# The last output block in two column parts

## The diff under test

The last block of the last quarter, `down(15, 1)`, is replaced by `last_down(True)` for the first 130 columns (decode rows and tile 6) and `last_down(False)` for the last 128 (tile 7). The second part writes to another PSUM bank. Both parts go through the same 66 weight tiles. The endings of tile 6 and tile 9 move into the second part, the order of the endings becomes 6, 9, 7, and ScalarE squares each part before it copies it. For tile 7 the sums start after the square, and its last transpose after the copy. Tile 7 alone is stored in two halves.

```diff
-Z_ORDER = (0, 1, 2, 3, 8, 4, 5, 6, 7, 9)
+Z_ORDER = (0, 1, 2, 3, 8, 4, 5, 6, 9, 7)
+CUT = 2 + P
...
+            def last_down(first):
+
+                cols = slice(0, CUT) if first else slice(CUT, NQ)
+                out = bank[1][:, cols] if first else bank[0][:, 3 * P:4 * P]
+                pe.wait_ge(ev_s, 30) if first else pe.wait_ge(z_sd, 7)
+                for kg, (k0, kn) in enumerate(KG):
+                    u = DOWN + 6 * 15 + kg
+                    if first and kg == 2:
+                        pe.wait_ge(ev_s, 31)
+                        pe.wait_ge(acc_s, 28)
+                        z_sums(4)
+                        z_sums(5).then_inc(z_pe, 1)
+                        pe.wait_ge(z_sd, 5)
+                        z_tile(4)
+                    elif first and kg == 5:
+                        z_tile(5)
+                    elif not first and kg == 2:
+                        pe.wait_ge(ev_s, 32)
+                        z_turns(6, (7,))
+                        z_sums(6).then_inc(z_pe, 1)
+                        z_bank_free(7)
+                        z_turns(7, range(7))
+                    elif not first and kg == 4:
+                        pe.wait_ge(acc_s, 32)
+                        pe.wait_ge(z_sd, 8)
+                        z_sums(9)
+                        z_tile(9)
+                    hi, lo, xh, xl = slot(u, 0), slot(u, 1), a_high_of(3, kg), a_low_of(3, kg)
+                    for k in range(kn):
+                        mm(out, hi[:, k, :], xh[:, k, cols], start=(kg == 0 and k == 0), stop=False)
+                        mm(out, hi[:, k, :], xl[:, k, cols], start=False, stop=False)
+                        ins = mm(out, lo[:, k, :], xh[:, k, cols], start=False, stop=(k0 + k == NF - 1))
+                ins.then_inc(pe_ev, 1)
...
-                down(n, 1)
-            pe.wait_ge(ev_s, 32)
-            for t in (6, 7):
-                z_turns(t, (7,))
-            z_sums(6)
+                if n < 15:
+                    down(n, 1)
+            last_down(True)
+            last_down(False)
+            pe.wait_ge(ev_s, 33)
+            pe.wait_ge(z_sd, 9)
             z_sums(7).then_inc(z_pe, 1)
-            pe.wait_ge(z_sd, 7)
-            pe.wait_ge(acc_s, 32)
-            z_sums(9)
-            z_tile(9)
+            pe.wait_ge(ev_s, 34)
+            z_turns(7, (7,)).then_inc(z_pe, 1)
...
+            def last_out(first):
+                cols = slice(0, CUT) if first else slice(CUT, NQ)
+                src = bank[1][:, cols] if first else bank[0][:, 3 * P:4 * P]
+                act.wait_ge(pe_ev, EVENTS + 12 * 15 + (7 if first else 8))
+                if first:
+                    act.wait_ge(acc_s, 28)
+                square = fn(sq[1][:, cols], src, ACT.Square)
+                if not first:
+                    square.then_inc(ev_s, 1)
+                fn(zq[3][:, 7, cols], src, ACT.Copy, scale=gpost[:, 7:8]).then_inc(ev_s, 1)
...
-            copy_out(15, 1)
-            for t in (6, 7, 9):
-                z_root(t)
+            last_out(True)
+            z_root(6)
+            z_root(9)
+            last_out(False)
+            z_root(7)
...
-            for t in (4, 5, 6, 7, 9):
+            for t in (4, 5, 6, 9, 7):
                 z_final(t)
```

More of the change, by code:

```diff
@@ L96 @@
 SUMMED = before(NJ, 2, 7)
-Z_ORDER = (0, 1, 2, 3, 8, 4, 5, 6, 7, 9)
-Z_SUMMED = {0: 1, 1: 1, 2: 1, 3: 1, 8: 1, 4: 7, 5: 7, 6: 10, 7: 10, 9: 11}
-Z_TURNED = {0: 2, 1: 3, 2: 4, 3: 5, 8: 6, 4: 8, 5: 9, 6: 10, 7: 10, 9: 11}
+Z_ORDER = (0, 1, 2, 3, 8, 4, 5, 6, 9, 7)
+Z_SUMMED = {0: 1, 1: 1, 2: 1, 3: 1, 8: 1, 4: 7, 5: 7, 6: 10, 9: 11, 7: 12}
+Z_TURNED = {0: 2, 1: 3, 2: 4, 3: 5, 8: 6, 4: 8, 5: 9, 6: 10, 9: 11, 7: 13}
+CUT = 2 + P
 def job_of(q):
@@ L539, in z_sum @@
         def z_sum(t):
-            ps = half[1][0] if t in (0, 1, 2, 3, 8) else bank[1] if t in (6, 7) else bank[0]
+            ps = half[1][0] if t in (0, 1, 2, 3, 8) else bank[1] if t in (6, 7, 9) else bank[0]
             n = Z_ORDER.index(t)
@@ L762, in _ @@
                 sp.dma_start(z_x(t), x1_rows(t)).then_inc(x_in[t], 16)
-            z_store(4)
-            z_store(5)
-            for t in (6, 7):
[L766 to L771, removed]
+            for t in (4, 5, 6, 9):
+                z_store(t)
+            for a in range(2):
+                sp.wait_ge(z_s, 2 * Z_ORDER.index(7) + a + 1)
+                sp.dma_start(yp[7][:, 512 * a:512 * a + 512], z_x(7)[:, 512 * a:512 * a + 512]).then_inc(z_out, 16)
+            sp.wait_ge(z_out, 176)
             sp.wait_ge(kv_d, 16 * 52)
@@ L1337, in down @@
                         z_turns(6, range(7))
[L1338 to L1349, removed]
                     if c == 0:
```

## The program it belongs to

```python
D_MODEL, SEQ, DEC_BATCH, D_FF = 1024, 1024, 8, 2816

def _rmsnorm(x, g):
    y = x * lax.rsqrt(jnp.mean(x * x, axis=-1, keepdims=True) + EPS)
    return y * g

def _layer(x, ...):
    ...
    h = _rmsnorm(x, g_fp)
    f = (jax.nn.silu(h @ w_g) * (h @ w_u)) @ w_d
    x = x + _rmsnorm(f, g_fq)
    return x, rows, vs
```

## The kernel as it stood

| what | value |
|---|---|
| time, median of 3 | 1509.16 us (1507.65 to 1509.18) |
| the profiled execution's own time | 1510.78 us |
| its span | 1508.7 us |
| mean granted clock of TensorE | 0.994 of full speed |
| TensorE matmul busy | 1484.0 us, 98% |
| VectorE, ScalarE, GpSimd busy | 732.6, 595.7, 214.5 us |
| share of TensorE in the chain that ended last | 92% |
| down-projection matmuls (L1357, L1358, L1359) | 3 x 704, 128x128 weights, 258 columns |

### One profiled run, no edit

The page is one execution under the profiler, slowest core; times in us unless marked ns, Lnnn a source line. Parts: engine busy times, 40 slices in busy tenths (PEclk is TensorE's granted clock), DMA queues, the critical chain, the costliest instruction groups (busy, mean ns, idle before and its releaser), DMA issues.

```text
span 1508.7 us, 26632 instructions
## 1 busy us (share of the span) xinstructions
PE 1484.0 (98%) x11001; PEld 1437.7 (95%) x11001; DVE 732.6 (49%) x1328; ACT 595.7 (39%) x1183; POOL 214.5 (14%) x225
## 2 busy tenths in 40 slices
PE   7999999999999999999999999999999999999998
PEld 7999999999999999997789999999999999999997
DVE  6104551342213447575677757655755583225323
ACT  6215543453124532246585333333333363235322
POOL 1000000000000026150002324222422210002000
PEclk9999999999999999999999999999999999999999
DMA  5111103011112026135653222232222484346341
GB/s 197 48 50 43 43 30 102 29 29 43 42 43 83 27 95 195 57 98 170 207 148 119 71 85 92 71 99 85 88 89 85 137 261 112 105 111 203 110 143 57
DMA packets 186665, 147.09 MB, mean 97 GB/s; under 512 B 7002, under 2 KB 168802, under 8 KB 186548
## 3 DMA queue, kind: packets, MB, share of 16 engines
q1 hardware_dynamic: 182656, 133.31, 29.3%
q0 software_dynamic: 2720, 7.89, 1.7%
q10 hardware_dynamic: 1172, 4.23, 0.7%
HBM read 121.84 MB, written 23.58 MB: 96 GB/s over the span
## 4 chain that ended last, share of the span: by engine, by line
PE 92%; DVE 4%; ACT 1%; DMA 1%; issue 1%; DVEq 0%; ACTq 0%
PE bank L787 9%; PE bank L789 9%; PE bank L788 9%; PE bank L1357 6%; PE bank L1358 6%; PE bank L1359 6%; PE bankC L787 3%; PE bankC L789 3%; PE bankC L788 3%; PE psAB L1285 3%; PE bank L1285 3%; PE psAB L1287 3%; PE psAB L1286 3%; PE bank L1286 3%; PE bank L1287 3%; PE psT L783 3%
## 5 line engine op out<-in xcount | busy, mean ns | idle before, releaser
L787 PE MATMUL bank<-h_hi,w_hi 128*128 128x344 f32 x752 | 249.2, 331 | 3.1 <-DVE h_lo L2001 3.0
L789 PE MATMUL bank<-h_hi,w_lo 128*128 128x344 f32 x752 | 241.2, 321 | 0.0
L788 PE MATMUL bank<-h_lo,w_hi 128*128 128x344 f32 x752 | 241.0, 321 | 0.0
L1357 PE MATMUL bank<-a_hi,s_hi 128*128 128x258 f32 x704 | 200.9, 285 | 2.5 <-DVE a_lo L2500 2.3
L1358 PE MATMUL bank<-a_lo,s_hi 128*128 128x258 f32 x704 | 199.5, 283 | 0.0
L1359 PE MATMUL bank<-a_hi,s_lo 128*128 128x258 f32 x704 | 199.4, 283 | 0.0
L1988 DVE TENSOR_TENSOR w_lo<-w_raw,w_hi 128x1024 fp32r<-128x1024 f32 x71 | 87.6, 1234 | 204.8 <-ACT w_hi L1398 142.9
L787 PEld LDWEIGHTS bank<-h_hi,w_hi 128*128 128x128 f32 x752 | 142.5, 190 | 7.5 <-POOL w_lo L2663 3.2
L788 PEld LDWEIGHTS bank<-h_lo,w_hi 128*128 128x128 f32 x752 | 142.3, 189 | 0.0
L789 PEld LDWEIGHTS bank<-h_hi,w_lo 128*128 128x128 f32 x752 | 142.2, 189 | 0.0
L1357 PEld LDWEIGHTS bank<-a_hi,s_hi 128*128 128x128 f32 x704 | 133.7, 190 | 2.9 <-issue 2.8
(11 more groups left out here) (527 smaller groups left out, 3671.0 us busy)
## 6 DMA issues: line engine op xcount, KB each, us to landing
rawd<-in_w_down SPq DMA_DIRECT2D x32, 704.0 KB, 6.6
w_raw<-in_w_in SPq DMA_DIRECT2D x42, 512.0 KB, 4.0
raw<-in_w_gate SPq DMA_DIRECT2D x26, 512.0 KB, 4.0
raw<-in_w_up SPq DMA_DIRECT2D x26, 512.0 KB, 5.3
w_raw<-in_w_out SPq DMA_DIRECT2D x24, 512.0 KB, 3.7
a_raw<-a_rows SPq DMA_DIRECT2D x20, 516.0 KB, 6.4
a_rows<-ab SPq DMA_DIRECT2D x18, 516.0 KB, 2.7
xin<-in_x_prompt SPq DMA_DIRECT2D x8, 512.0 KB, 7.6
```

The source lines that it names most:

```text
L787: mm(out[:, 0:TG], w_hi[par][:, ws], hi[:, k, tgc[tg]], start=first, stop=False)
L788: mm(out[:, 0:TG], w_hi[par][:, ws], lo[:, k, tgc[tg]], start=False, stop=False)
L789: return mm(out[:, 0:TG], w_lo[par][:, ws], hi[:, k, tgc[tg]], start=False, stop=last)
L1357: mm(out, hi[:, k, :], xh[:, k, :], start=(kg == 0 and k == 0), stop=False)
```

## Timing with the edit

The kernel needs nearly the same time, 0.29% more.

| | before | after |
|---|---|---|
| time, median | 1509.16 us (7 runs, 1507.36 to 1509.40) | 1513.37 us (7 runs, 1512.22 to 1514.15) |
| ratio to before, 95% interval | | 1.0029 [1.0020, 1.0039] |
| span of the profiled execution | 1508.7 us | 1510.1 us |
| first matmul of the whole down-projection | 1233.4 us | 1230.1 us |
| from there to the end of the span | 275.3 us | 280.0 us |

The kernel became 4.2 us slower. The two profiled spans differ by 1.4 us only, because this execution of the changed kernel reached the down-projection 3.3 us earlier, ahead of anything that the change touches. The profiled execution of the kernel before had a mean granted clock of 0.994 against 0.997; between 600 and 640 us, for one, it was 0.96 against 1.00.

What follows compares the result with a forecast made beforehand. The prediction took TensorE to bound the kernel: 6.6 us for doubled matmuls plus 1.5 of moved work less 3.4 of shorter tail made it 4.7 us slower, so 1514 us, range 1508 to 1529.

Steps and rivals of the forecast that it cites:

- one-column sums: Float32 matmuls in this kernel that stream nothing: 0.11 us each is weight load; narrow float32r was assumed bound the same way.
- The work that moved ahead of the last matmul: On TensorE, tile 6's last transpose and sums and the decode tile's sums and eight transposes add about 1.5 us.
- the split: In the last output block, 132 narrow matmuls take 14.5 us where 66 took 7.9 us, adding 6.6 us.
- The shorter tail: After the last matmul only tile 7 is left to finish: 5.8 us instead of 9.2, 3.4 us saved.
- The worse case: Last block: narrow float32r falls to plain float32's rate, 132 matmuls take 29 us, time about 1528; three chances in ten.
- The way to the other side: Last block: narrow matmuls take 0.06 us with the load hidden, time 1507.3 us; chance of faster 0.06.

## Afterwards

### Why the prediction was right

**What bounds.** The prediction said that TensorE alone sets the time in the last block, so that every matmul added there counts in full. It does: with the last block cut in two and nothing else changed the kernel took 1515.74 us against 1509.03, 6.7 more, and its last block grew by 6.8 us.

**The main cause.** The kernel went from 1509.16 to 1513.37 us because the weight loads of the last block are done twice, once for 130 token columns and once for 128, and a float32r matmul this narrow costs its weight load: 0.111 us, where the uncut 258 columns cost 0.119. So 66 matmuls became 132 at nearly the old price, 132 x 0.111 - 66 x 0.119 = 6.8 us more. (Every matmul loads its own weights, so these are 66 loads and not 66 different tiles: 22 high parts, loaded for two matmuls each, and 22 low parts.) Three things show that it is the load. Matmuls of 130 and 128 columns in the changed kernel, and of 194 and 64 with the cut at another place, all started 0.11 us apart. With 64 instead of 128 weight columns in the second part, and the same 128 streaming columns, the distance fell to 0.06. And that kernel took 1510.47 us, 1.4 over the kernel before, where the changed kernel was 4.2 over it. The prediction had this price from one-column sums in float32, which start 0.11 us apart and stream nothing; it carried that over from float32 to float32r as an assumption, and the assumption held.

The Trainium skill ("TensorE: Matmul & The Clock Gate", section "LDWEIGHTS (loading the stationary operand)") says that a weight load takes about its number of columns divided by 1.2, in ns. Estimated from it, that is 107 ns at 128 columns and 53 ns at 64; the traces have 0.111 and 0.061 us between matmuls that are bound by the load, so they agree within 0.01 us. The same page of the Trainium skill, section "Weight-path perf modes — Fast Weight Load (FWL) and DoubleRow", has the fast weight load on at 128 weight columns for types other than FP32. If float32r counts as such a type, this trace doesn't agree: it is no faster to load than float32, with 0.11 us between starts and recorded durations of 0.192 us for both.

**The work that moved ahead of the last matmul.** The forecast was 1.5 us, for tile 6's last transpose and sums and the decode tile's sums and eight transposes. The block ahead became 0.77 us shorter, as tile 7's first seven transposes left it for the last block, and the last block 9.06 longer; less the 6.8 of the split this leaves 1.5.

**The shorter tail.** The forecast was 5.8 us in place of 9.2 from the end of the last matmul to the end of the span (its terms add up to 5.7). Measured 5.7: square 0.29, sums 0.62, root 0.27, reciprocal 0.17 and two additions 1.41 with small gaps between, and 2.8 from the end of the last addition to the end of the span. Of the saved 3.6 us, 3.0 come from VectorE, which has one ending to do instead of three (from its reciprocal to its last addition 1.6 us instead of 4.6); 1.1 from an earlier start of that ending (1.3 us after the last matmul instead of 2.4); and 0.5 are given back by the last store, 2.8 us instead of 2.2. The square ahead of the copy does little alone: without the cut it shortened the tail from 9.2 to 8.8 us, and the time, 1508.62 us, can't be told from 1509.03.

**Sum.** Forecast 6.6 + 1.5 - 3.4 = 4.7 us; in the traces, from the start of the block ahead to the end, 34.09 - 29.37 = 4.7; in the timed medians 1513.37 - 1509.16 = 4.2. That the trace and the forecast meet at 4.7 is closer than the terms deserve, as the split was 0.2 larger than forecast and the saving 0.2 larger too. The worse case, in which narrow float32r falls to the rate of plain float32 and the time is 1528 us, had three chances in ten, and the range reached to 1529 for its sake. The traces exclude it: 0.11 us at every narrow width, and one record a matmul. The way to the other side, in which narrow matmuls take 0.06 us, the split is free and the time is 1507.3 us, is excluded as well. Half the weights show how far that is: with 0.06 in the second part alone the kernel is still 1.4 us slower than before.

A step outside the forecast missed: for the square placed first without the cut, 0.9 us of shorter tail were expected and 0.4 came, since VectorE waits for the last transposes too.

### What to carry to other kernels

Before a matmul loop is cut along the streaming dimension so that the first part can be finished early, multiply the number of its matmuls, each of which loads its weights again, by the price of a load. Here about 66 further loads of 0.11 us, 6.8 us in all, bought a tail that is 3.6 us shorter. The price can be read ahead of time from back-to-back matmuls with as many weight columns that stream only a column or two; here the 0.11 us of float32 sums held for float32r. An estimate from these numbers: with the 1.5 us of work that moved along, the gain of 3.6 us would pay for about (3.6 - 1.5) / (2 x 0.111 - 0.119) = 20 matmuls done twice and not for 66. Whether a cut of only the last 20 still shortens the tail as much was not run.

### What the runs showed of the hardware

- Back-to-back float32r matmuls with 128x128 weights start 0.111 us apart at 64, 128, 130 and 194 streaming columns, and 0.119 us apart at 258. Down from 258 columns there is almost nothing to gain.
- With 128x64 weights and 128 columns they start 0.061 us apart.
- Narrow float32r matmuls keep the single record of the wide ones, and with 128 weight columns their duration stays at 0.27 to 0.28 us; only the distance between starts tells what they cost.
- Float32 transposes leave one record each, unlike the other float32 matmuls with their two, and start 0.11 us apart at 128 streaming columns even with 4 weight columns.
- The last store costs more when it is half of a token tile (256 KB) than when it is four decode rows (16 KB): 2.8 against 2.2 us from the last addition to the end of the span.
